# Delta levels: X by transposition of XT, and copies of the changed columns alone

**Profiler page.** The page is one execution under the profiler, slowest core; times in us unless marked ns, Lnnn a source line. Parts: engine busy times, 40 slices in busy tenths (PEclk is TensorE's granted clock), DMA queues, the critical chain, the costliest instruction groups (busy, mean ns, idle before and its releaser), DMA issues.

```text
span 3422.4 us, 47301 instructions
## 1 busy us (share of the span) xinstructions
PE 3297.6 (96%) x17232; PEld 2767.2 (81%) x17232; DVE 1545.6 (45%) x2049; ACT 864.0 (25%) x1291; POOL 1707.1 (50%) x1748
## 2 busy tenths in 40 slices
PE   8999999999999999999999999999998999999996
PEld 7877888888888888888788887787777878778685
DVE  6722245444544454445441314343355565631723
ACT  5411133322332233223320102111113333310411
POOL 0255634433433353335326777766665555556684
PEclk9999999999999999999999999999999999999998
DMA  6322212111221122112224223322223222223222
GB/s 237 125 86 91 93 44 79 68 55 55 74 74 55 55 74 74 55 55 86 89 73 171 91 98 135 105 81 91 98 101 115 74 87 70 93 93 123 76 97 86
DMA packets 53530, 306.52 MB, mean 90 GB/s; under 512 B 5044, under 2 KB 7220, under 8 KB 21716
## 3 DMA queue, kind: packets, MB, share of 16 engines
q1 hardware_dynamic: 34528, 248.53, 21.0%
q10 hardware_dynamic: 18932, 57.00, 4.4%
HBM read 284.74 MB, written 20.77 MB: 89 GB/s over the span
## 4 chain that ended last, share of the span: by engine, by line
PE 83%; DVE 11%; ACT 3%; issue 2%; DMA 1%; ACTq 0%; DVEq 0%
PE gemm_ps L410 19%; PE gemm_ps L412 19%; PE gemm_ps L411 19%; DVE arena L849 8%; PE bankC L557 4%; PE bankB L555 3%; PE bankA L545 3%; PE gemm_ps L766 2%; DVE a_lo L849 2%; PE gemm_ps L768 2%; PE gemm_ps L767 2%; ACT arena L1549 2%; PE bankA L722 2%; DVE arena L855 1%; ACT a_hi L1549 1%
## 5 line engine op out<-in xcount | busy, mean ns | idle before, releaser
L410 PE MATMUL gemm_ps<-a_hi,w_hi 128*128 128x512 f32 (+1 forms) x3472 | 1383.5, 398 | 14.9 <-DVE a_lo L849 13.5
L386 POOL CAST w_hi<-w_raw 128x512 fp32r<-128x512 f32 x872 | 549.3, 672 | 1668.5 <-issue 1508.4
L412 PE MATMUL gemm_ps<-a_hi,w_lo 128*128 128x512 f32 (+1 forms) x3472 | 1330.3, 383 | 0.0
L411 PE MATMUL gemm_ps<-a_lo,w_hi 128*128 128x512 f32 (+1 forms) x3472 | 1328.5, 383 | 0.0
L378 POOL TENSOR_TENSOR w_lo<-w_raw,w_hi 128x512 fp32r<-128x512 f32 x872 | 1161.6, 1363 | 4.2
L410 PEld LDWEIGHTS gemm_ps<-a_hi,w_hi 128*128 128x128 f32 x3472 | 656.3, 189 | 147.9 <-DVE a_lo L849 16.3
L412 PEld LDWEIGHTS gemm_ps<-a_hi,w_lo 128*128 128x128 f32 x3472 | 654.6, 189 | 130.1
L411 PEld LDWEIGHTS gemm_ps<-a_lo,w_hi 128*128 128x128 f32 x3472 | 656.5, 189 | 121.4 <-issue 8.7
L849 DVE TENSOR_TENSOR arena<-gemm_ps,arena 128x512 f32<-128x512 f32 (+3 forms) x161 | 107.1, 665 | 613.8 <-PE gemm_ps L412 494.0
L849 DVE RECIPROCAL arena<-arena 128x512 f32<-128x512 f32 (+2 forms) x70 | 172.8, 2468 | 322.0 <-ACT arena L1549 320.0
L1549 ACT ACTIVATE arena<-arena 128x512 f32<-128x512 f32 (+5 forms) x350 | 214.6, 613 | 392.8 <-DVE arena L849 377.8
(11 more groups left out here) (162 smaller groups left out, 2692.0 us busy)
## 6 DMA issues: line engine op xcount, KB each, us to landing
w_raw<-w_stream SPq DMA_DIRECT2D x236, 1024.0 KB, 4.8
y_scratch<-arena ACTq DMA_DIRECT2D x20, 512.0 KB, 3.5
arena<-y_scratch ACTq DMA_DIRECT2D x13, 512.0 KB, 4.2
arena<-gc_scratch ACTq DMA_DIRECT2D x12, 512.0 KB, 3.7
arena<-x_t ACTq DMA_DIRECT2D x2, 2048.0 KB, 10.0
arena<-y_scratch ACTq DMA_DIRECT2D x1, 4096.0 KB, 25.4
x_scratch<-arena ACTq DMA_DIRECT2D x1, 4096.0 KB, 15.9
y_out<-arena ACTq DMA_DIRECT2D x4, 1024.0 KB, 3.9
```

Source lines behind the costliest of these rows:

```text
L386: pool.tensor_copy(part(w_hi, w, q), part(w_raw, w, q)).then_inc(pool_step, 1)
L410: pe.matmul(o, hi, a_hi[:, k, 0:width], start=(k == 0), stop=False)
L411: pe.matmul(o, hi, a_lo[:, k, 0:width], start=False, stop=False)
L412: last = pe.matmul(o, lo, a_hi[:, k, 0:width], start=False, stop=(k == KT - 1))
```

**Old kernel.**

| what | value |
|---|---|
| median of three runs | 3426.75 us (3426.71 to 3431.73) |
| profiled execution, its own time | 3424.14 us |
| span in the profile | 3422.4 us |
| TensorE busy | 3297.6 us, 96% |
| VectorE busy | 1545.6 us, 45% |
| ScalarE busy | 864.0 us, 25% |
| GpSimd busy | 1707.1 us, 50% |
| granted TensorE clock, mean | 0.991 |

**Task.**

```python
def gated_delta_rule(q, k, v, g, beta):
    C, N = DN_CHUNK, S // DN_CHUNK
    ...
    gc = jnp.cumsum(g, axis=-1)
    decay = jnp.exp(jnp.where(incl, gc[..., :, None] - gc[..., None, :], -jnp.inf))
    kk = jnp.einsum("bhncd,bhnjd->bhncj", k, k)
    m = jnp.where(strict, beta[..., :, None] * kk * decay, 0.0) + jnp.eye(C, dtype=f32)
    rhs = jnp.concatenate([v * beta[..., None], k * (beta * jnp.exp(gc))[..., None]], axis=-1)
    sol = lax.linalg.triangular_solve(m, rhs, left_side=True, lower=True, unit_diagonal=True)
    u0, w = sol[..., :dv], sol[..., dv:]
    ...
    def step(state, inp):
        u0_c, w_c, qk_c, qd_c, kd_c, cd_c = inp
        u = u0_c - jnp.einsum("bhcd,bhde->bhce", w_c, state)
        o = jnp.einsum("bhcd,bhde->bhce", qd_c, state) + jnp.einsum("bhcj,bhje->bhce", qk_c, u)
        state = cd_c[..., None, None] * state + jnp.einsum("bhcd,bhce->bhde", kd_c, u)
        return state, o
```

**Patch.** At levels 1 to 5 X is no longer computed by a product of its own: the "whole" step makes only the transposed product in bankC, VectorE updates XT, and a new step "turn" transposes XT into bankB, from where ScalarE copies all of X. Level 6 keeps its steps, which had no product for X. At levels 2 to 6 the copy of T1 and the masked copy of XT take only the columns that the level uses or changes, which is half of them. The order of the steps of the levels 1 to 5, and the places of the gemm steps among them, change too.

```diff
-            + [(s, l, a, w) for l in range(1, LEVELS)
-               for s, a, w in (("half", 0, 2), ("half", 1, 0), ("whole", 0, 1), ("whole", 1, 0))]
+            + [(s, l, a, w) for l in range(1, LEVELS - 1)
+               for s, a, w in (("half", 0, 0), ("half", 1, 0), ("whole", 0, 0), ("whole", 1, 1), ("turn", 0, 1),
+                               ("turn", 1, 1))]
+            + [(s, LEVELS - 1, a, w) for s, a, w in (("half", 0, 2), ("half", 1, 0), ("whole", 0, 1), ("whole", 1, 0))]
...
+        def half_columns(x, l, second):
+
+            h = 1 << l
+            return x.rearrange("p (b t) -> p b t", t=2 * h)[:, :, h * second:h * second + h]
+
+        def level_mask(mask, l, second):
+
+            h = 1 << l
+            m = half_columns(mask[:, l, :], l, second)
+            return m[:, None, :, :].to_broadcast([P, NB, P // (2 * h), h])
+
+        def level_blocks(x, l, second):
+
+            h = 1 << l
+            return x.rearrange("p (n b t) -> p n b t", n=NB, t=2 * h)[:, :, :, h * second:h * second + h]
+
+        def chunks(x, a):
+
+            return x[:, a, :, :].rearrange("p n t -> p (n t)")
+
...
+        def product_count(j, l, a):
+
+            return (4 * (LEVELS - 2) + 2) * j + 4 * (l - 1) + a + 1
...
                     if l > 1:
-                        pe.wait_ge(s["lvl"], level_count(j, l - 1, a))
+                        pe.wait_ge(s["t1_sbuf"], product_count(j, l - 1, a) + 2)
...
                     for n in range(NB):
-                        if l < LEVELS - 1:
-                            pe.matmul(quad(bankB)[:, a, n, :], XT[:, a, n, :], T1[:, a, n, :],
-                                      start=True, stop=True)
                         last = pe.matmul(quad(bankC)[:, a, n, :], T1[:, a, n, :], XT[:, a, n, :],
                                          start=True, stop=True)
+                    last.then_inc(s["dd"], 1)
+                elif step[0] == "turn":
+                    l, a = step[1:3]
+                    pe.wait_ge(s["lvl"], level_count(j, l, a))
+                    for n in range(NB):
+                        last = pe.transpose(quad(bankB)[:, a, n, :], XT[:, a, n, :], ident)
                     last.then_inc(s["dd"], 1)
...
-                    v.wait_ge(s["dd"], level_count(j, l, a))
-                    if l < LEVELS - 1:
-                        copy_after(v.copy_predicated, X[:, a, :, :], low[:, l:l + 1, :].to_broadcast([P, NB, P]),
-                                   quad(bankB)[:, a, :, :])
-                    copy_after(v.copy_predicated, XT[:, a, :, :], lowT[:, l:l + 1, :].to_broadcast([P, NB, P]),
-                               quad(bankC)[:, a, :, :], sem=s["lvl"], value=level_count(j, l, a))
+                    v.wait_ge(s["dd"], product_count(j, l, a))
+                    if l == 1:
+                        changed = (XT[:, a, :, :], lowT[:, l:l + 1, :].to_broadcast([P, NB, P]), quad(bankC)[:, a, :, :])
+                    else:
+                        changed = (level_blocks(chunks(XT, a), l, 1), level_mask(lowT, l, 1),
+                                   level_blocks(bankC[:, a, :], l, 1))
+                    copy_after(v.copy_predicated, *changed, sem=s["lvl"], value=level_count(j, l, a))
...
-                    op(T1[:, a, :, :], quad(bankA)[:, a, :, :], ACT.Copy, s["t1_sbuf"], level_count(j, l, a))
+                    t1, t1_ps = chunks(T1, a), bankA[:, a, :]
+                    if l > 1:
+                        t1, t1_ps = half_columns(t1, l, 0), half_columns(t1_ps, l, 0)
+                    op(t1, t1_ps, ACT.Copy, s["t1_sbuf"], product_count(j, l, a))
+                elif step[0] == "turn":
+                    l, a = step[1:3]
+                    act.wait_ge(s["dd"], product_count(j, l, a) + 2)
+                    op(X[:, a, :, :], quad(bankB)[:, a, :, :], ACT.Copy, s["t1_sbuf"], product_count(j, l, a) + 2)
```

More of the change, by code:

```diff
@@ L549, in dn_mix @@
                     l, a = step[1:3]
-                    pe.wait_ge(s["t1_sbuf"], level_count(j, l, a))
+                    pe.wait_ge(s["t1_sbuf"], product_count(j, l, a))
                     if l == 1:
@@ L2111 @@
             + [("values", 0)])
-DN_VECTOR_STEPS = 48
+DN_VECTOR_STEPS = 38
 def kernel(**inputs):
```

**Predicted.** TensorE, busy 96% of the span, was taken to bound the kernel: 3426.75 - 50 + 17 + 16 + 5, about 3414 us, said as 3412 because the removal may be worth a little more; range 3392 to 3431.

**Outcome.** Run time stayed within half a per cent, down by 0.34%.

The changed kernel takes 3415.53 us in the median of seven runs (3413.29 to 3420.64), the kernel before 3426.75 us (3425.89 to 3431.73). The ratio is 0.9966, with a 95% interval of 0.9956 to 0.9975: 11 us, a third of a per cent, faster. The profiled execution after took 3414.93 us with a span of 3413.1 us.

The account below looks back on a forecast made before the run.

Parts of the forecast that it names:

- a removal that might be worth more than 50: Levels 1 to 5: the removal may be worth a little more than about 50 us, so 3412 was said, not about 3414.
- The removed products: Levels 1 to 5: four products (0.8 us) become four transpositions (0.4 us), 5 levels x 2 heads x 12 trips: about 50 us less.
- The wait of level 1's wholes: Level 1: two gemm steps of up to 0.78 us no longer cover the kd_ready wait: about 1.4 us x 12, 17 us.
- ScalarE's silu of an evicted tile: Level 4: tile 1's silu, waiting for three tap operations, stands ahead of the first T1 copy: 1.4 us x 11, 16 us.
- The change between gemm and level work: Gemm steps stand singly, with one more change between gemm and level work per level: about 5 us given back.
- The shorter VectorE copies and the narrower ScalarE copies are off the path: Claimed these copies are off the path while TensorE has other work; no size given.
- covered by the other half's products: Other levels: the 0.60 us T1 copy, shorter for half the columns, is covered by products of 0.8 us, barely.
- The way in which the change could have lost: ScalarE's T1 copies not covered: 0.5 us twice at 5 levels in 12 trips, 60 us more, near 3450 us; slower: 0.12.

**Why the prediction was right, and which of its terms were off.**

It forecast 3412 us from four terms: about 50 us less for the products that made X, and 17, 16 and 5 us given back by the new order of the steps. They add up to 3414.75 us; some 3 us more were taken off for a removal that might be worth more than 50. The kernel took 3415.53 us, 11 us less than before. Direction and size were right, and so was the main cause: **on a TensorE that works almost without a gap, the transposition halves the instructions that make X, which is 4.40 us of a trip's 114.65, and the new order gives 3.10 us of it, two thirds, back in two waits.** That the sum came out within 4 us owes something to luck: one term was some 4 us too large, and about 5 us that no term had, drops of TensorE's clock, came on top.

- The removed products were put at 50 us. With a product in place of the transposition, and all else as changed, the kernel took 3474.84 us and an undisturbed trip, one without a drop of the clock, 117.27 us against 113.25: 4.02 us a trip, 48 us over 12 trips. That run's shorter wait at level 4 (11.8 us in place of 16.9 in all, 0.46 a trip) hides a little; from the kernel before to the changed one, a level without a wait became 7.42 - 6.54 = 0.88 us shorter, 53 us over 5 levels and 12 trips.
- The wait of level 1's wholes (the steps that make the new blocks of XT) for VectorE's signal kd_ready was to grow by 1.4 us a trip, 17 us in all. It grew from 12.1 to 27.3 us, over 11 trips, as the last one has no such wait. With two of the gemm steps, the weight products that fill TensorE's time, put back ahead of it, it was 12.0 us, a trip became 1.30 us shorter (14.3 us over 11), and the kernel took 3398.31 us.
- ScalarE's silu of an evicted tile, ahead of its first copy of a product T1 at level 4, was to cost 1.4 us a trip, 16 us. With the silu behind the T1 copies an undisturbed trip was 1.79 us shorter, 19.7 us over the 11 trips that have it; the kernel took 3407.56 us, as more trips had a drop of the clock.
- The change between gemm and level work was put at 5 us, and this term is wrong. The first gemm step after level work does take 0.78 us in place of 0.69, but sixteen level instructions ahead of a gemm step hold TensorE 1.70 us and ahead of more level work 1.79 us. The two cancel. A level without a wait gains 0.88 us where eight instructions of 0.112 us are worth 0.90, so what is left is near 1 us over the kernel.
- "The shorter VectorE copies and the narrower ScalarE copies are off the path" is the step that failed most. With full-width copies an undisturbed trip took 114.13 us in place of 113.25, and the kernel 3439.25 us, slower than before the change. The prediction's later words, that the T1 copy is "covered by the other half's products", "barely", name the reason for the levels' part of it: the margin was smaller than the 0.21 us by which the copy shrank (0.60 to 0.39 us), and a level took 6.67 us in place of 6.54. Another part, 2.9 us in all, is the wait of the step behind the levels for the wider masked copy of VectorE. The sum needed no term for it, as the changed kernel has the narrow copies.
- The drop of the clock was not forecast. In three of the ten inner trips (those between the first and the last) the granted clock falls to 0.50, that is from 2.4 to 1.2 GHz, about a microsecond after the 2.4 us wait of level 1 has ended, and the trip is 1.58 us longer: about 5 us. The Trainium skill (TensorE: Matmul & The Clock Gate, "What's actually happening") says that a monitor sets the clock's gate by how busy TensorE has been recently; the trace agrees in that no inner trip has the drop where the wait was cut to 1 us.

The account of an undisturbed trip: five levels shorter by 0.88 us each are 4.40 less; level 1 gives back 1.34 (9.16 - 8.70 + 0.88) and level 4 1.76 (8.35 - 7.47 + 0.88); what follows the levels gains 0.1. That is 1.40 us, as 114.65 became 113.25. Over the ten inner trips of the profiled executions it is 14.0 us, of which the three drops take 4.7; the 9.3 us that are left are the measured ones (1146.6 us before, 1137.3 after). The rest of the program changed little in sum, as the whole span became 9.3 us shorter too, 3422.4 to 3413.1 us; the medians lie 11 us apart.

The way in which the change could have lost, T1 copies exposed by 0.5 us twice a level, did not come about: in the levels without a wait, halves and wholes follow each other without a gap.

**What to carry to other kernels.**

When an engine without gaps gets less work, count what the new order puts in front of it: an in-order list of steps pays for each wait that the moved filler work used to cover, even if the change itself never touches the producer. Look at the margin of a cover, not only at whether it covers: 0.2 us more on a copy was enough to show. And a wait on TensorE may cost more than its length, when the clock falls at its end: here 1.6 us more behind a wait of 2.4 us.

**What the runs showed that was not expected.**

The same wait brings the drop of the clock in very different shares of the trips. With a wait of some 2.4 us at level 1 it came in three of ten trips of the changed kernel, in eight of ten with the wide copies, in eight with the silu moved, and in seven with products in place of the transpositions; with the wait cut to 1 us it came in none, nor before the change, where the wait was 1 us too. Each drop costs about 1.6 us. The transposition itself is not its cause, since products in its place have it too, and the shortened wait has none with the transpositions kept. It is regular within a run: in the changed kernel every third inner trip has it, and these trips begin 341.3 us apart (at 778.33, 1119.65 and 1460.98); with products in place of the transpositions every third one is without it. Why one trip has it and the next one has not stays open all the same: the Trainium skill (TensorE: Matmul & The Clock Gate, "What's actually happening") says that the window of the monitor that sets the clock runs freely and does not start with the program, and the even spacing of trips that are alike up to the wait agrees with that; no run here tells it from another cause.

ScalarE's copy from PSUM took 384 ns for 256 columns and 597 ns for 512, which is 0.83 ns a column and a fixed 171 ns. The Trainium skill (ScalarE: Activation LUTs, "What ACT_TABLE_LOAD costs") has 0.833 ns a column, and the trace agrees. So half of the columns save a third of the copy, and VectorE's masked copy saves somewhat more: 442 ns in place of 734.
